# Spatial mixing of a gMLP layer: the two halo tokens summed with four stationary columns while v streams, the own tokens of a tile in one PSUM bank

### What is the reference?

```python
def mixer_gmlp(h, w_in, b_in, v_norm_g, w_s, b_s, w_out):
    z = jax.nn.gelu(h @ w_in + b_in)
    u, v = jnp.split(z, 2, axis=-1)                      # 2048 features each
    v = rms_norm(v, v_norm_g)
    v = v.reshape(bsz, s // 128, 128, 4, 512)            # chunks, tokens, groups, features
    ws = jnp.where(mask, w_s, 0)                         # causal, 4 x 128 x 128
    v = jnp.einsum('gts,bcsgd->bctgd', ws, v) + b_s.T[:, :, None]
    return (u * v.reshape(bsz, s, 2048)) @ w_out
def conv_ffn(h, w_up, conv_w, conv_b, w_down):           # conv_w has 3 taps
    z = causal_dwconv(h @ w_up, conv_w) + conv_b
    g, v = jnp.split(z, 2, axis=-1)
    return (jax.nn.silu(g) * v) @ w_down
```

### What was edited?

The three chunks were treated alike before; now the halo tokens are taken out of `mix(i)`. Once, ahead of the first tile, `halo_sums` makes the four columns of the mixing matrix (2 hi, 2 lo) the stationary operand and streams 512 features of v against them, hi and lo, for each of 4 groups, into four rows of a bank. ScalarE and VectorE copy these rows to SBUF (two banks each), four transposes bring the features back onto partitions, and four small VectorE operations form the halo columns of all 16 tiles. A tile's own sums (2 chunks x hi/lo x 128) now fill exactly one bank instead of parts of two, and four banks rotate instead of two pairs. Mixing runs four tiles behind u instead of three, and GpSimd multiplies in two operations, 2 and 256 columns wide.

```diff
-    MIX_LAG = 3
+    MIX_LAG = 4
+    BLOCK = 32
...
         def mix_bank(i):
-            return MIX_BANKS[2 * (i % 2)]
+            return MIX_BANKS[(i + 1) % len(MIX_BANKS)]
...
+                    if i == MIX_LAG - 1:
+                        act.wait_ge(rows_cleared, 1)
+                        for g in range(0, GROUPS, 2):
+                            act.wait_ge(halo_summed, g + 1)
+                            nc.scalar.activation(halo_rows[g * BLOCK:g * BLOCK + 2 * HALO, :],
+                                                 ps[0:2 * HALO, MIX_BANKS[g], :], ACT.Copy).then_inc(halo_taken[g], 1)
...
             def mix_drain(i):
...
-                nc.vector.scalar_tensor_tensor(out=into, in0=sums[:, :, 0:BOTH], scalar=g_v[:, i:i + 1], in1=bias,
+                nc.vector.scalar_tensor_tensor(out=into, in0=sums[:, :, 0, :], scalar=g_v[:, i:i + 1], in1=b_own[:, g],
                                                op0=ALU.mult, op1=ALU.add).then_inc(mix_half, 1)
                 dve.wait_ge(mix_half, i + 1)
-                nc.vector.scalar_tensor_tensor(out=into, in0=sums[:, :, BOTH:2 * BOTH], scalar=g_v[:, i:i + 1], in1=into,
+                nc.vector.scalar_tensor_tensor(out=into, in0=sums[:, :, 1, :], scalar=g_v[:, i:i + 1], in1=into,
                                                op0=ALU.mult, op1=ALU.add).then_inc(mix_drained, 1)
+
+            def halo_drain():
...
+                dve.wait_ge(halo_turned, 1)
+                nc.vector.tensor_copy(into, turned[:, :, :, 0:HALO]).then_inc(halo_step, 1)
...
+                nc.vector.tensor_tensor(into, into, turned[:, :, :, HALO:2 * HALO], ALU.add).then_inc(halo_step, 1)
...
+                nc.vector.tensor_tensor(into, into, gain, ALU.mult).then_inc(halo_step, 1)
...
+                nc.vector.tensor_tensor(into, into, bias, ALU.add).then_inc(halo_step, 1)
...
             for i in range(AT):
...
-                nc.gpsimd.tensor_tensor(mixed[:, i % MIX_RING, 0:WIDE], mixed[:, i % MIX_RING, 0:WIDE], u[:, i % U_RING, :],
+                if i == 0:
+                    pool.wait_ge(halo_step, 4)
+                nc.gpsimd.tensor_tensor(mixed[:, i % MIX_RING, 0:HALO], halo_mixed[:, i, :], u[:, i % U_RING, 0:HALO],
                                         ALU.mult).then_inc(gate_done, 1)
+                nc.gpsimd.tensor_tensor(mixed[:, i % MIX_RING, HALO:WIDE], mixed[:, i % MIX_RING, HALO:WIDE],
+                                        u[:, i % U_RING, HALO:WIDE], ALU.mult).then_inc(gate_done, 1)
...
             def mix(i):
...
-                for c, (bank, at, width) in enumerate(((0, 0, HALO), (0, HALO, P), (1, 0, BOTH))):
+                for c in range(1, CH):
...
-                    nc.tensor.matmul(both, v_hi, ws_split[:, :, g, cols], start=True, stop=False)
-                    mm = nc.tensor.matmul(both[:, 0, :], v_lo, ws_split[:, 0, g, cols], start=False, stop=True)
+                    at = (c - 1) * 2 * P
+                    nc.tensor.matmul(ps[:, mix_bank(i), at:at + 2 * P], v_hi, ws_own[:, c - 1, g], start=True, stop=False)
+                    mm = nc.tensor.matmul(ps[:, mix_bank(i), at:at + P], v_lo, ws_own[:, c - 1, g, 0, :],
+                                          start=False, stop=True)
                 mm.then_inc(mix_done, 1)
+            def halo_sums():
...
+                for g in range(GROUPS):
+                    cols = slice(g * COLS, (g + 1) * COLS)
+                    nc.tensor.matmul(ps[0:2 * HALO, MIX_BANKS[g], :], ws_halo[:, g], v[:, 0, 0, cols],
+                                     start=True, stop=False)
+                    nc.tensor.matmul(ps[0:HALO, MIX_BANKS[g], :], ws_halo[:, g, 0, :], v[:, 1, 0, cols],
+                                     start=False, stop=True).then_inc(halo_summed, 1)
+            def halo_turn():
...
+                for t in range(COLS // P):
+                    mm = nc.tensor.matmul(ps[:, MIX_BANKS[0], t * P:(t + 1) * P], halo_rows[:, t * P:(t + 1) * P],
+                                          ident[:, :], start=True, stop=True, is_transpose=True)
+                mm.then_inc(halo_turned, 1)
...
+                if i == MIX_LAG - 1:
+                    halo_sums()
+                if i == MIX_LAG:
+                    halo_turn()
                 if i >= MIX_LAG:
                     mix(i - MIX_LAG)
```

More of the change, by code:

```diff
@@ L34, in program @@
     WIDE = TOKENS + HALO
-    BOTH = P + HALO
     OWN = P - HALO
@@ L111, in program @@
         MIX_RING = 4
-        mixed = sb("mixed", [P, MIX_RING, 2 * BOTH])
+        mixed = sb("mixed", [P, MIX_RING, WIDE])
         normed = sb("normed", [P, 2, WIDE])
@@ L116, in program @@
         ws = sb("ws", [P, GROUPS, P])
-        ws_split = sb("ws_split", [P, 2, GROUPS, 2 * BOTH], f32r)
+        ws_own = sb("ws_own", [P, CH - 1, GROUPS, 2, P], f32r)
+        ws_halo = sb("ws_halo", [P, GROUPS, 2, HALO], f32r)
+        halo_rows = sb("halo_rows", [P, COLS])
+        halo_mixed = sb("halo_mixed", [P, AT, HALO])
         par = sb("par", [P, params.shape[1]])
@@ L126, in program @@
         b_v, g_out = row[:, :], row[:, 0:D]
-        b_s = sb("b_s", [P, GROUPS * 2 * BOTH])
+        b_s = sb("b_s", [P, GROUPS * WIDE])
+        b_own = b_s[:, 0:GROUPS * TOKENS].rearrange("p (g c n) -> p g c n", g=GROUPS, c=CH - 1)
+        b_halo = b_s[:, GROUPS * TOKENS:].rearrange("p (g r) -> p g r", g=GROUPS)
         ident = sb("ident", [P, P])
@@ L216, in program @@
         ws_ready = sem("ws_ready")
-        ws_padded = sem("ws_padded")
+        rows_cleared = sem("rows_cleared")
+        halo_summed = sem("halo_summed")
+        halo_taken = [sem(f"halo_taken{g}") for g in range(GROUPS)]
+        halo_turned = sem("halo_turned")
+        halo_step = sem("halo_step")
         u_gelu = sem("u_gelu")
@@ L254, in program, with ws_part @@
         WS_PARTS = ((OWN, P, 0), (0, P, HALO), (0, P, HALO + P))
+        def ws_part(c, s):
+            return ws_own[:, c - 1, :, s, :] if c else ws_halo[:, :, s, :]
         X2_WINDOWS = (0, P, WIDE - P)
@@ L321, in gated_hi @@
             def gated_hi(i):
-                act.wait_ge(gate_done, i + 1)
-                nc.scalar.activation(gated[:, 0, i, :], mixed[:, i % MIX_RING, 0:WIDE], ACT.Copy).then_inc(gated_hi_ready, 1)
+                act.wait_ge(gate_done, 2 * (i + 1))
+                nc.scalar.activation(gated[:, 0, i, :], mixed[:, i % MIX_RING, :], ACT.Copy).then_inc(gated_hi_ready, 1)
             def x_hi(k):
@@ L371, in _ @@
                     act.wait_ge(root_ready, 2)
-                    for c, (t0, t1, col) in enumerate(WS_PARTS):
-                        nc.scalar.activation(ws_split[:, 0, :, col:col + t1 - t0], ws[:, :, t0:t1], ACT.Copy,
+                    for c in range(CH):
+                        nc.scalar.activation(ws_part(c, 0), ws[:, :, OWN if c == 0 else 0:P], ACT.Copy,
                                              scale=r_v[:, c:c + 1]).then_inc(ws_hi_ready, 1)
@@ L386, in _ @@
                     if i >= U_RING:
-                        act.wait_ge(gate_done, i - U_RING + 1)
+                        act.wait_ge(gate_done, 2 * (i - U_RING + 1))
                     nc.scalar.activation(u[:, i % U_RING, :], ps[:, u_bank(i), 0:WIDE], ACT.Gelu_apprx_tanh,
                                          bias=b_u[:, i:i + 1]).then_inc(u_gelu, 1)
+                    if i == MIX_LAG - 1:
[4 more added lines that the diff above has]
+                                                 ps[0:2 * HALO, MIX_BANKS[g], :], ACT.Copy).then_inc(halo_taken[g], 1)
                 for k in H_STEPS.get(p, ()):
@@ L487, in mix_drain @@
                 g = i // (AT // GROUPS)
[L488 to L491, removed]
+                sums = ps[:, mix_bank(i), :].rearrange("p (c s n) -> p c s n", c=CH - 1, s=2)
+                into = mixed[:, i % MIX_RING, HALO:WIDE].rearrange("p (c n) -> p c n", c=CH - 1)
                 dve.wait_ge(mix_done, i + 1)
@@ L494, in mix_drain @@
                     dve.wait_ge(gated_ready, i - MIX_RING + 1)
-                nc.vector.scalar_tensor_tensor(out=into, in0=sums[:, :, 0:BOTH], scalar=g_v[:, i:i + 1], in1=bias,
+                nc.vector.scalar_tensor_tensor(out=into, in0=sums[:, :, 0, :], scalar=g_v[:, i:i + 1], in1=b_own[:, g],
                                                op0=ALU.mult, op1=ALU.add).then_inc(mix_half, 1)
                 dve.wait_ge(mix_half, i + 1)
-                nc.vector.scalar_tensor_tensor(out=into, in0=sums[:, :, BOTH:2 * BOTH], scalar=g_v[:, i:i + 1], in1=into,
+                nc.vector.scalar_tensor_tensor(out=into, in0=sums[:, :, 1, :], scalar=g_v[:, i:i + 1], in1=into,
                                                op0=ALU.mult, op1=ALU.add).then_inc(mix_drained, 1)
+            def halo_drain():
+                per = AT // GROUPS
+                turned = ps[:, MIX_BANKS[0], :].rearrange("p (t g r) -> p g t r", t=per, g=GROUPS)
+                into = halo_mixed[:, :, :].rearrange("p (g t) r -> p g t r", g=GROUPS)
```

(64 more changed lines are left out.)

### Where does the old version spend its time?

The page is one execution under the profiler, slowest core; times in us unless marked ns, Lnnn a source line. Parts: engine busy times, 40 slices in busy tenths (PEclk is TensorE's granted clock), DMA queues, the critical chain, the costliest instruction groups (busy, mean ns, idle before and its releaser), DMA issues.

```text
span 375.9 us, 6385 instructions; the slowest of 8 cores (375.0 to 375.9 us)
## 1 busy us (share of the span) xinstructions
PE 367.5 (98%) x2526; PEld 342.4 (91%) x2526; DVE 265.7 (71%) x403; ACT 215.1 (57%) x348; POOL 37.5 (10%) x52
## 2 busy tenths in 40 slices
PE   7999999999999999999999999999999999999994
PEld 6788888899999999999999999999999998888882
DVE  2694469689676687555799999988888887455321
ACT  4862795786544544535476668666566655434413
POOL 0002103210221230101231000000000000000001
PEclk9999999999999999999999999999999999999999
DMA  7999333346667424655454556555555554454302
GB/s 163 336 311 259 149 112 112 112 169 195 189 145 201 143 83 168 207 188 188 155 184 147 169 174 214 203 195 189 195 177 175 183 197 175 168 202 174 129 0 112
DMA packets 19326, 65.29 MB, mean 174 GB/s; under 512 B 2272, under 2 KB 3424, under 8 KB 19168
## 3 DMA queue, kind: packets, MB, share of 16 engines
q1 hardware_dynamic: 19152, 64.87, 52.2%
q10 hardware_dynamic: 144, 0.01, 0.0%
HBM read 63.82 MB, written 1.05 MB: 173 GB/s over the span
## 4 chain that ended last, share of the span: by engine, by line
PE 95%; DMA 2%; issue 1%; DVE 0%; ACT 0%; SPq 0%; POOLq 0%; POOL 0%; ACTq 0%
PE ps L745 91%; DMA w_raw<-weights 2%; PE ps L793 2%; PE ps L794 1%; PE ps L920 0%; PE ps L769 0%; PE ps L775 0%; DVE scratch L691 0%; DVE w_lo L557 0%; ACT w_hi L345 0%; POOLq L69 0%; POOL r_out L698 0%; ACT scratch L388 0%; SPq L269 0%; SPq L262 0%
## 5 line engine op out<-in xcount | busy, mean ns | idle before, releaser
L447 DVE TENSOR_TENSOR w_lo<-w_raw,w_hi 128x1024 fp32r<-128x1024 f32 x112 | 139.1, 1243 | 71.1 <-ACT w_hi L301 70.4
L301 ACT ACTIVATE w_hi<-w_raw 128x1024 fp32r<-128x1024 f32 x112 | 118.0, 1055 | 98.6 <-PE ps L745 97.1
L745 PE MATMUL ps<-operand_a,w_hi 128*128 128x258 f32 x768 | 138.5, 282 | 0.2 <-ACT scratch L388 0.2
L745 PEld LDWEIGHTS ps<-operand_a,w_hi 128*128 128x128 f32 x768 | 119.0, 189 | 0.4 <-ACT scratch L388 0.4
L745 PE MATMUL ps<-operand_a,w_lo 128*128 128x258 f32 x384 | 108.8, 283 | 0.0
L745 PE MATMUL ps<-operand_b,w_hi 128*128 128x258 f32 x448 | 82.3, 285 | 0.0
L745 PEld LDWEIGHTS ps<-operand_a,w_lo 128*128 128x128 f32 x384 | 72.5, 189 | 0.0
L745 PEld LDWEIGHTS ps<-operand_b,w_hi 128*128 128x128 f32 x448 | 69.3, 189 | 0.1
L745 PE MATMUL ps<-operand_b,w_lo 128*128 128x258 f32 x224 | 63.2, 282 | 0.0
L745 PE MATMUL ps<-w_hi,operand_a 128*128 128x512 f32 x186 | 59.1, 396 | 1.3 <-DVE w_lo L557 1.3
L745 PE MATMUL ps<-w_hi,operand_c 128*128 128x512 f32 x176 | 55.7, 395 | 0.0
(11 more groups left out here) (88 smaller groups left out, 295.7 us busy)
## 6 DMA issues: line engine op xcount, KB each, us to landing
w_raw<-weights SPq DMA_DIRECT2D x112, 512.0 KB, 4.4
x<-x_t SPq DMA_DIRECT2D x8, 192.0 KB, 7.7
w_raw<-weights SPq DMA_DIRECT2D x4, 256.0 KB, 7.0
row<-v_bias SPq DMA_DIRECT2D x1, 1024.0 KB, 9.1
out<-scratch SPq DMA_DIRECT2D x4, 256.0 KB, 2.5
b_s<-gate_bias SPq DMA_DIRECT2D x1, 520.0 KB, 12.1
row<-out_gain SPq DMA_DIRECT2D x1, 512.0 KB, 8.2
ws<-gate_w SPq DMA_DIRECT2D x1, 256.0 KB, 8.9
```

Of the source, the lines that this page charges most:

```text
L301: nc.scalar.activation(w_hi[:, p % SPLIT, :], w_raw[:, p % RAW, :], ACT.Copy).then_inc(w_hi_ready, 1)
L447: nc.vector.tensor_tensor(w_lo[:, p % SPLIT, :], w_raw[:, p % RAW, :], w_hi[:, p % SPLIT, :].bitcast(f32), ALU.subtract).then_inc(w_ready, 1)
L745: mm = nc.tensor.matmul(out_ap, left[l], right[r], start=first and n == 0, stop=last and n == 2)
```

### How fast was the old version?

| what | before |
|---|---|
| time, median of 3 runs | 377.88 us (377.82 to 394.89) |
| profiled execution | 377.58 us |
| its span on the slowest core | 375.9 us (all cores 375.0 to 375.9) |
| TensorE busy | 367.5 us, 98% |
| VectorE / ScalarE / GpSimd busy | 71% / 57% / 10% |
| chain that ended last | TensorE 95% (line 745 alone 91%, mixing 2% and 1%) |
| granted TensorE clock | 9 tenths or more in each of the 40 slices |

### Faster or slower?

New time over old: 1.042, so slower.

| what | after |
|---|---|
| time, median of 4 runs | 393.74 us (393.24 to 394.4) |
| ratio to the kernel before, first comparison | 1.042, 95% interval 1.0376 to 1.0465 |
| ratio on a second occasion, the same kernel unaltered | 0.9973, interval 0.9961 to 0.9986 (377.38 us against 378.18) |
| ratio on a third occasion | 0.9984, interval 0.9972 to 0.9997 (377.34 us against 377.99) |
| profiled execution of the first comparison, span | 393.82 us, 392.1 us on the slowest core |

So the first comparison, which timed the change, made it 4.2% slower, and two later ones make it 0.2 to 0.3% faster. The first ratio leaves out executions in which one die was slower than the other or the time far above the kernel's fastest, so of the kernel before 394.89 and 406.6 us fell out and 377.82 and 377.88 stayed, while two of the changed kernel's four, in which both dies held two slow cores, stayed in.

What follows compares the result with a forecast made beforehand. The prediction took TensorE, busy 98% of the span, to bound the kernel. Its terms, -2.7 + 2.2 - 0.2, made some 0.7 us less: 377.2 us, range 376.0 to 378.5.

Steps and rivals of the forecast that it cites:

- slower by over 2%: Whole kernel: outcome given chance 0.03, beside 0.96 for within 2% and 0.01 for faster by over 2%.
- TensorE waiting for the mixing chain: Rival: longer chain of drain, gatings, split lags TensorE half a microsecond in each of 16 tiles; 386 us; slower outcome 0.03.
- The 0.17 us less per tile: Each tile's mixing on TensorE: 0.65 us falls to 0.48 without the two tiny matmuls, 2.7 us over 16 tiles.
- 2 x 0.24: Each tile's mixing: two matmul pairs remain, each paced like the last pair of before, 0.24 us, together 0.48 us.
- The eight matmuls of 512 columns: Added once on TensorE for the halo sums: at a pace of 0.23 us each, 1.84 us.
- the four transposes: Added once on TensorE for the halo features: 0.10 us each, 0.4 us together.
- four stationary columns: Halo matmuls on TensorE: four stationary columns were taken to cost the stream no less time than 128.
- No lasting wait: TensorE beside the added copies and small operations: no lasting wait expected, with a whole feature product between sums and transposes.
- VectorE's room: Added copies and small operations: VectorE, among engines 71%, 57% and 10% busy, was taken to have room for its share.
- the wait of 0.25 us for the last gelu: Ahead of the first output panel: may go, with three mixings instead of two ahead; counted as 0.2 us less.
- The longer lag at the end: End of mixing: leaves VectorE about one more drain, which may cost some tenths of a microsecond.

### Why was the prediction wrong?

The prediction said 377.2 us, within 376.0 to 378.5, as the change would take 2.7 us off TensorE's path, add 2.2 and perhaps save a wait of 0.25. Measured were 393.74 us.

**The main cause of the measured outcome is the granted clock, not the time that the changed work takes.** In each of the four timed executions two or four cores ran at a mean clock of 0.92 and took 391 to 393 us, while the others ran the same program at 0.995 or more in 374 to 376 us; the time is that of the slowest core. In the profiled one the clock of the lowered cores was 0.81 from 11 us to 171 or 174 us, at least 160 us. The first matmul of the change starts over 80 us after that fall. Beside it the kernel before took 377.82, 377.88, 394.89 and 406.6 us, so that it, too, came out long in two of four. In the lowered stretch three 258-column matmuls took 0.40 us on a lowered core (111.37 to 111.77) and 0.36 on a full one (96.53 to 96.89), so 160 us of such work loses about 160 x (1 - 0.36/0.40) = 16 us; the two groups of cores lie 16.8 us apart (medians 391.95 and 375.15).

**The step that failed** is the one that read all terms and the range at full clock, which put the clock's term at nothing. The prediction took TensorE's pace from rows of an execution with 9 tenths or more in every slice and gave, without a reason, no place to an execution in which the clock falls, though one of the three times of the kernel before was 394.89 us, 17 us above the two others. It held "slower by over 2%" for 0.03 and thought only of TensorE waiting for the mixing chain. The time that came, 393.74 us, lies by that third time, whose clock no trace shows, and it is no wait for the mixing chain: on lowered core 7 TensorE was busy 10.00 of 10 us in nearly every stretch from 20 to 380 us.

**Was it still the change?** The changed kernel, timed again unaltered on two further occasions, took 377.38 and 377.34 us, ratios 0.9973 (0.9961 to 0.9986) and 0.9984 (0.9972 to 0.9997). Lowered cores came in 1 of its 24 executions there and in 2 of 46 of the kernel before, in one of these two at the same 0.92 and 392 us. Putting the change's one early instruction, a GpSimd clearing, into the kernel before left it at 378.07 us without a lowered core; moving it 35 us back in the changed kernel left it at 377.62 with one in 12. A small influence of the change on how often the clock falls isn't excluded by such counts; a large one is not seen. What made the clock fall so often on the first occasion stays open.

**The sum, term by term, at full clock.** The 0.17 us less per tile, 2.7 us over 16 tiles, was too small: in one pair of tiles it was 0.21, and over the whole stretch 3.6 us. The whole mixing takes 0.41 us (0.65 before) and not 2 x 0.24, as the first pair of matmuls takes 0.18 and only the second 0.23; the feature product behind it took 2.95 us in these rows and 2.92 in those of before. Dropping the tiny matmuls alone from 14 tiles of the kernel before took 2.9 us off, and a tile then took the changed kernel's 3.36 us, which shows that they are the whole of this term.

The eight matmuls of 512 columns, put at 1.84 us, measured 1.85, and the four transposes, put at 0.4 us, 0.39: four stationary columns streamed no faster than 128. No lasting wait was expected; once, TensorE waited 0.35 us for VectorE's last copy of the halo rows. VectorE's room, read from its share of the whole span, was not there at that moment: it split weights until 89.61 us, and two such copies then took 1.40 us. With the halo work left out core 0 was 2.8 us quicker over the stretch from the first product of u to the end of the last mixing, and the kernel took 2.4 us less, 374.94 us; the forecast was 2.2 us.

That the wait of 0.25 us for the last gelu might go was wrong: it stayed at 0.25, since the three shorter mixings ahead of it now fill 1.48 us (128.52 to 130.00) where the two filled 1.49 (129.82 to 131.31). The longer lag at the end cost TensorE no wait. So -3.6 + 2.8 makes some 0.75 us less (60.48 to 59.73 us on core 0) against a forecast of 0.7, and the two ratios at full clock are worth 1.0 and 0.6 us. That the two figures meet is luck in part: one term was short by 0.9, the other by 0.6, and the 0.2 of the gelu's wait did not come.

### What carries over to other kernels?

Look at the granted clock and span of every core before explaining a difference of some per cent: cores that run one program 17 us apart, the longer ones at a lower clock, point to the clock, and what starts only behind the fall can be ruled out as its cause in that execution. Where one time of the kernel before lies far above the others, give that outcome a place in the forecast. A matmul of 2 or 4 columns cost TensorE here 0.1 us and not its columns, but gathering 16 pairs of them into eight streams of 512 columns gave most of it back, 2.8 of 3.6 us, since a stream of 512 columns took the same 0.23 us against 4 or 2 stationary columns as against 128. And an engine's share over the whole span does not say that it is free at the moment when a copy is wanted.

### What did the runs show of the hardware that was not expected?

- Cores 0 and 1, 2 and 3, 4 and 5, 6 and 7 fell together, with mean clocks within 0.004 of each other, also where the other pair of the die fell by another amount (0.880 and 0.952, 0.833 and 0.901) or not at all (0.920 and 0.997). One pair of a die low and the other at full clock was seen on either die.
- The span follows the mean clock: 375 us at 0.997, 385 at 0.952, 392 at 0.92, 397 at 0.901, 401.6 at 0.880, 414.3 at 0.833.
- At 0.81 of the clock three 258-column matmuls took 0.40 us instead of 0.36, 11% longer and not the 23% of 1/0.81. Their 774 columns in 0.40 us are 1.94 columns a ns, which is 0.81 of 2.4; in 0.36 us they are 2.15 a ns, short of 2.4. So at full clock something besides the stream of columns seems to hold the pace; no run shows what.
- A stream of 512 columns against 4 or 2 stationary columns keeps the pace of 0.23 us that it has against 128.
